# A wider weight ring for the last part of a decoder step, and its norm rows moved to another DMA queue

## Chip, cores and metric

One Trainium2 chip, all 8 cores, one launch; no core waits for another. The metric is the device time of the slowest core in microseconds (us), the median of several runs.

## The reference, cut to what matters

Two trunk layers, each a half-step SwiGLU FFN, a token mixer and a second half-step FFN: six sub-layers n = 0 to 5. Mixer n = 1 is attention (8 forgetting heads, 8 retention heads), mixer n = 4 a gated 3-tap convolution. Around every sub-layer:

```
h = x * (1 + sc) + sh            # adaLN rows of the sequence
y = sublayer(h)                  # FFN: silu(h W_a) * (h W_b), times W_out
x = layernorm(alpha * x + gate * y) * ln_g + ln_b
```

The prompt has 512 rows, and 8 samples have one row each. All is float32.

## The kernel before

**Rows.** Each core computes 68 rows of its own (64 of the prompt, 2 of halo, 2 samples). Sub-layer 0 and the keys and values of attention are computed for all 512 prompt rows on every core; from the output projection of attention on, a core has only its 68 rows, and the weights are what has to be moved.

**The weight stream.** All weights but adaLN's are one stream of 166 chunks of 128x2048 float32 (1 MB, about 1.05 million bytes), in the order of use (`STREAM`, L66 to L83). Chunks 47 to 50 are attention's output projection (`FREE_FROM` = 47), 51 to 83 the FFN n = 2 (`WIDE_FROM` = 51), 84 to 116 the FFN n = 3, 117 to 132 the convolution mixer n = 4, 133 to 165 the last FFN n = 5. SyncE loads a chunk into a raw slot (L468). ScalarE writes its high part `w_hi` (float32r, L1066), VectorE the rest `w_lo = raw - w_hi` (L1296), and TensorE makes three products of 512 columns in place of each one: hi x hi, hi x lo, lo x hi (L668). A chunk of the 68-row part costs 12 such matmuls. A raw slot is free again when `w_lo` of its chunk is written (event `lo_dve`), a pair `w_hi`/`w_lo` when TensorE has used it (event `w_used`).

**The rings.** `ring_slots` (L89) gives each chunk a raw slot and a pair: up to chunk 50 four slots and two pairs, from 51 on nine slots and three pairs. Five of the slots and the third pair lie where attention keeps its data. SyncE opens them by `slots_open` (L585 to L601): one after the last score (event `scored` = 8), three after the retention heads are joined and the first sample's output is made (`ret_cat_made`, `slot_out`), one after the joined heads are split (`cat_lo` = 2). So chunk 53 is loaded during attention, 54 to 57 after it, and chunk k from 58 on when `w_lo` of chunk k - 9 is written. `lead` says how many chunks ahead of TensorE the two splitting engines work.

**The norm rows.** Each sub-layer needs `m_gate`, `m_lng`, `m_lnb` for its own norm and `m_sc`, `m_sh` for the next input: one row each, copied to 66 or 68 partitions (some 272 KB each, 1.39 million bytes a set), with a small second copy for the two sample rows: 8 DMAs a set, 4 for the last one. They have one buffer, free when the norm before has written x (event `mods_free`, L1693). SyncE issues them in its one order with the weights: it comes to the first chunk of sub-layer n in its loop (L602 to L609), waits there for `mods_free`, issues the 8, and goes on with weights. On VectorE, `prepare(n, 0)` (L1647) waits for the whole set. It stands at group 4 of an FFN (8 chunks in) and at group 2 of the convolution mixer (4 chunks in); for n = 1 it stands ahead of the split of chunk 49. VectorE works in its written order, so every later `w_lo` is queued behind this wait.

**GpSimd** issues only the gathers of the paged cache (L622), the last one during attention; from there to the end it has nothing to do.

Of the kernel before, what the change touches and what calls it, by code (L numbers as in the profile page):

```python
# [19 lines left out]
D = 1024  # L20
# [3 lines left out]
NH = 8  # L24
# [11 lines left out]
SLOTS = 2  # L36
PR = HALO + OWN
ROWS = PR + SLOTS
# [7 lines left out]
NSUB = 6  # L46
# [36 lines left out]
NW = len(STREAM)  # L83
BIG = AT["in", EVEN, 4, 0]
FREE_FROM = AT["out", EVEN, 0, 0]
WIDE_FROM = AT["in", 2, 0, 0]


def ring_slots():  # L89

    raw, cut, last_raw, last_cut, plan = 0, 0, {}, {}, []
    for c in range(NW):
        nraw, ncut = (RAW_RING, 2) if c < WIDE_FROM else (RAW_RING + 5, 3)
        if c == WIDE_FROM:

            order = sorted(range(nraw), key=lambda s: (last_raw.get(s, NW) > FREE_FROM + 1, last_raw.get(s, -1)))
            cuts = sorted(range(ncut), key=lambda s: last_cut.get(s, -1))
        if c < WIDE_FROM:
            r, h = c % nraw, c % ncut
        else:  # L100
            r, h = order[(c - WIDE_FROM) % nraw], cuts[(c - WIDE_FROM) % ncut]
        plan.append((r, h, last_raw.get(r), last_cut.get(h)))
        last_raw[r], last_cut[h] = c, c
    return plan


RING = ring_slots()


def lead(c):  # L110

    return 1 if c + 1 < WIDE_FROM else 2

# [135 lines left out]
def build_step(nc, a, out):  # L249
# [7 lines left out]
    with ExitStack() as ctx:  # L257
# [36 lines left out]

        raw_at = [R_RAW + s * KB8 for s in range(RAW_RING)] + [R_ADA, R_ADA + KB8, R_G, R_G + KB8, R_ADA + 2 * KB8]
        raw = [put(f"raw{s}", [128, CHUNK], at) for s, at in enumerate(raw_at)]
# [106 lines left out]
        def ev(name):  # L403
            if name not in named:
                named[name] = ctx.enter_context(nc.semaphore(name))
            return named[name]
# [10 lines left out]

        raw_full = [ev(f"raw_full{s}") for s in range(len(raw))]
        ada_full = [ev(f"ada_full{s}") for s in range(ADA_RING)]
        row_stored = [ev(f"row_stored{u}") for u in range(4)]  # L420
        raw_uses = {}
        raw_count = []
        for r, *_ in RING:
            raw_uses[r] = raw_uses.get(r, 0) + 1
            raw_count.append(raw_uses[r])
        block = ctx.enter_context(nc.Block())
# [29 lines left out]
        def _(sp):  # L456
            next_w, slots_open = [0], [RAW_RING]

            def w_refill(c):

                while next_w[0] < NW:
                    k = next_w[0]
                    slot, _, before, _ = RING[k]
                    if before is None and slot >= slots_open[0] or before is not None and before > c + lead(c):
                        return
                    if before is not None:
                        sp.wait_ge(ev("lo_dve"), before + 1)
                    sp.dma_start(raw[slot][:, :], a["w_all"][k]).then_inc(raw_full[slot], 16)  # L468
                    next_w[0] += 1

# [100 lines left out]
            sp.wait_ge(ev("state_made"), SLOTS * 4)  # L571
            sp.dma_start(out["ret_slots"], new_state[:, :, :, :].rearrange("p s m e -> p (s m e)")).then_inc(ev("stored"), 16)
            def load_next(n):

                load_rows(m_sc, 3 * n + 4, "mods_in")
                load_rows(m_sh, 3 * n + 3, "mods_in")

            def load_norm(n):

                load_rows(m_gate, 3 * n + 2, "mods_in")  # L580
                for tile, name in ((m_lng, "ln_g"), (m_lnb, "ln_b")):
                    sp.dma_start(tile[0:ROWS, :], a[name][n].partition_broadcast(ROWS)).then_inc(ev("mods_in"), 16)


            sp.wait_ge(ev("scored"), NH)  # L585
            slots_open[0] = RAW_RING + 1
            w_refill(FREE_FROM)
            load_next(EVEN)
            sp.wait_ge(ev("ret_state_made"), 2)
            sp.dma_start(out["ret_prompt"], ret_state[:, :, :].rearrange("p m e -> p (m e)")).then_inc(ev("kv_stored"), 16)  # L590


            load_norm(EVEN)
            sp.wait_ge(ev("ret_cat_made"), 1)
            sp.wait_ge(ev("slot_out"), 1)
            slots_open[0] = RAW_RING + 4
            w_refill(FREE_FROM)
            sp.wait_ge(ev("cat_lo"), 2)
            sp.wait_ge(ev("kv_stored"), 16 * 3)
            slots_open[0] = RAW_RING + 5  # L600
            w_refill(FREE_FROM)  # L601
            for c in range(FREE_FROM, NW):  # L602
                w_refill(c)
                side, n, g, q = STREAM[c]
                if n > EVEN and (side, g, q) == ("in", 0, 0):
                    sp.wait_ge(ev("mods_free"), n - EVEN)
                    load_norm(n)
                    if n + 1 < NSUB:
                        load_next(n)  # L609
                if (side, n, g) == ("out", ODD, 0):  # L610
                    sp.wait_ge(ev("cu_made"), 2)
                    sp.dma_start(out["u"], cu[:, :]).then_inc(ev("stored"), 16)
            sp.wait_ge(ev("y_made"), 1)
            sp.dma_start(out["y"], x[0:ROWS, 0, :]).then_inc(ev("stored"), 16)
            sp.wait_ge(ev("stored"), 16 * 5)


        @block.gpsimd
        def _(pool):
# [37 lines left out]
            for s in range(SLOTS):  # L657
                pool.wait_ge(ev("k_read"), RUN // 2 * (s + 1))
                gather(a["cache_v"], pages[:, s, :, :].rearrange("p g c -> p (g c)"), s, f"v_in{s}")


        @block.tensor
        def _(pe):
# [7 lines left out]
            def weights(c):  # L671

                pe.wait_ge(ev("lo_dve"), c + 1)
                cut = RING[c][1]
                return lambda u, width: (w_hi[cut][:, u:u + width], w_lo[cut][:, u:u + width])
# [379 lines left out]
        def _(act):  # L1055
            next_cut = [0]

            def cut_until(last):

                while next_cut[0] <= min(last, NW - 1):  # L1060
                    c = next_cut[0]
                    slot, cut, _, before = RING[c]
                    act.wait_ge(raw_full[slot], 16 * raw_count[c])
                    if before is not None:
                        act.wait_ge(ev("w_used"), before + 1)
                    act.activation(w_hi[cut][:, :], raw[slot][:, :], ACT.Identity).then_inc(ev("hi_done"), 1)  # L1066
                    next_cut[0] += 1
# [219 lines left out]
        def _(dve):  # L1287
            next_cut = [0]

            def cut_until(last):  # L1290

                while next_cut[0] <= min(last, NW - 1):
                    c = next_cut[0]
                    slot, cut = RING[c][:2]
                    dve.wait_ge(ev("hi_done"), c + 1)
                    dve.tensor_tensor(w_lo[cut][:, :], raw[slot][:, :], w_hi[cut][:, :].bitcast(F32), ALU.subtract  # L1296
                                      ).then_inc(ev("lo_dve"), 1)
                    next_cut[0] += 1
# [542 lines left out]
```

## Time and profile before

| | us |
|---|---|
| median of 3 runs (1182.90 to 1184.03) | 1182.98 |
| the profiled execution, its own time | 1185.47 |
| its slowest core's span (core 6) | 1183.7 |
| the other cores' spans | 1164.3 to 1182.1 |

A span runs from a core's first to its last instruction; 1.8 us lie around it. The part with which the change deals begins at about 716 us (the last score of attention) and ends with the span. Times of rows are us from the start of the core's span.

### The profile page before, as it was taken

To read this page: it belongs to the slowest core of one execution; us is meant where nothing else is said; L and a number is where in the kernel's file an instruction comes from. 1 tells how busy PE (TensorE), PEld (TensorE's weight loads), DVE (VectorE), ACT (ScalarE), POOL (GpSimd) and SP (SyncE) were. 2 spreads that over 40 slices of the span, in tenths; PEclk is the share of its full clock that TensorE was granted. 3 is DMA by queue.
4 is the path that set the end of the run, shared out by engine and by line. 5 is a ranking of instruction groups with operands and counts; after the bars stand their busy time and mean duration, and the time that the engine had idled before them with its cause. 6 is when DMAs were issued, how large, how long until landed. Compare 5 with 4: busy or idle time off the path is not lost.

```text
span 1183.7 us, 11599 instructions; the slowest of 8 cores (1164.3 to 1183.7 us)
## 1 busy us (share of the span) xinstructions
PE 1047.4 (88%) x4721; PEld 677.9 (57%) x4721; DVE 727.7 (61%) x744; ACT 431.3 (36%) x409; POOL 42.5 (4%) x34
## 2 busy tenths in 40 slices
PE   5598999999999999969997799699978997667995
PEld 1265667766668666857884377355544554334663
DVE  0644455555552655474526583799886979488986
ACT  1212221122221122233225512366655665335773
POOL 0100000000000000054000100000000000000000
PEclk9789999999999999979999755899989998778998
DMA  8988875277772585803236523699999997956990
GB/s 237 324 306 267 294 286 213 73 285 286 285 290 102 195 294 212 269 36 114 72 107 214 204 91 117 235 266 353 342 342 280 341 341 288 264 190 220 340 362 22
DMA packets 41317, 276.96 MB, mean 234 GB/s; under 512 B 5589, under 2 KB 5973, under 8 KB 10033
## 3 DMA queue, kind: packets, MB, share of 16 engines
q1 hardware_dynamic: 40625, 267.77, 65.6%
q0 software_dynamic: 640, 8.45, 1.8%
q8 instruction: 37, 0.61, 0.2%
q14 instruction: 15, 0.12, 0.0%
HBM read 274.76 MB, written 1.44 MB: 233 GB/s over the span
## 4 chain that ended last, share of the span: by engine, by line
PE 59%; DMA 19%; DVE 14%; ACT 4%; issue 2%; POOL 1%; SPq 1%; DVEq 0%; ACTq 0%
PE ps L668 45%; DMA raw<-w_all 12%; PE ps L689 6%; DVE w_lo L1296 5%; ACT w_hi L1066 3%; DMA m_sh<-mods 2%; DMA ada_w<-w_ada 2%; DMA e_lnb<-ln_b 1%; PE ps L902 1%; PE ps L713 1%; DMA const<-t_const 1%; PE ps L926 1%; POOL h_rows L639 1%; DMA mods<-mod_row 1%; PE ps L698 1%
## 5 line engine op out<-in xcount | busy, mean ns | idle before, releaser
L1296 DVE TENSOR_TENSOR w_lo<-raw,w_hi 128x2048 fp32r<-128x2048 f32 x166 | 378.9, 2290 | 303.9 <-ACT w_hi L1066 289.7
L1066 ACT ACTIVATE w_hi<-raw 128x2048 fp32r<-128x2048 f32 x166 | 317.1, 1913 | 362.0 <-PE ps L668 306.1
L668 PE MATMUL ps<-w_hi,h_hi 128*68 128x512 f32 (+1 forms) x416 | 168.6, 405 | 26.5 <-DVE w_lo L1296 23.4
L668 PE MATMUL ps<-w_hi,h_lo 128*68 128x512 f32 (+1 forms) x416 | 166.6, 400 | 0.0
L668 PE MATMUL ps<-w_lo,h_hi 128*68 128x512 f32 (+1 forms) x416 | 166.3, 400 | 0.0
L668 PE MATMUL ps<-h_hi,w_hi 128*128 128x512 f32 x384 | 159.0, 414 | 1.4 <-DVE h_lo L1335 1.4
L668 PE MATMUL ps<-h_lo,w_hi 128*128 128x512 f32 x384 | 151.3, 394 | 0.0
L668 PE MATMUL ps<-h_hi,w_lo 128*128 128x512 f32 x384 | 151.1, 393 | 0.0
L668 PEld LDWEIGHTS ps<-h_hi,w_hi 128*128 128x128 f32 x384 | 73.0, 190 | 69.4 <-issue 54.5
L668 PEld LDWEIGHTS ps<-w_hi,h_hi 128*68 128x68 f32 (+1 forms) x416 | 63.7, 153 | 63.0 <-DVE w_lo L1296 24.3
L689 PE MATMUL ps<-ada_w,cond_act 128*32 128x512 f32 x576 | 78.9, 623 | 6.2 <-DMA ada_w<-w_ada 6.2
L668 PEld LDWEIGHTS ps<-w_lo,h_hi 128*68 128x68 f32 (+1 forms) x416 | 63.7, 153 | 34.6 <-issue 2.2
L668 PEld LDWEIGHTS ps<-h_lo,w_hi 128*128 128x128 f32 x384 | 72.9, 190 | 16.5
L668 PEld LDWEIGHTS ps<-w_hi,h_lo 128*68 128x68 f32 (+1 forms) x416 | 63.9, 154 | 30.6 <-issue 1.9
L668 PEld LDWEIGHTS ps<-h_hi,w_lo 128*128 128x128 f32 x384 | 73.2, 191 | 13.3
L668 PE MATMUL ps<-w_hi,g_hi 128*128 128x512 f32 x176 | 69.5, 395 | 0.2
L668 PE MATMUL ps<-w_lo,g_hi 128*128 128x512 f32 x176 | 69.3, 394 | 0.0
L668 PE MATMUL ps<-w_hi,g_lo 128*128 128x512 f32 x176 | 69.3, 394 | 0.0
L668 PE MATMUL ps<-w_hi,hid_hi 128*68 128x512 f32 x148 | 59.9, 405 | 6.1 <-DVE w_lo L1296 5.9
L668 PE MATMUL ps<-w_hi,hid_lo 128*68 128x512 f32 x148 | 59.6, 403 | 0.0
L668 PE MATMUL ps<-w_lo,hid_hi 128*68 128x512 f32 x148 | 59.3, 401 | 0.0
L1107 ACT ACTIVATE silu_big<-ps 128x512 f32<-128x512 f32 x22 | 13.1, 597 | 94.4 <-PE ps L668 94.4
(270 smaller groups left out, 1016.0 us busy)
## 6 DMA issues: line engine op xcount, KB each, us to landing
raw<-w_all SPq DMA_DIRECT2D x166, 1024.0 KB, 17.4
ada_w<-w_ada SPq DMA_DIRECT2D x72, 1024.0 KB, 7.9
x<-x_in SPq DMA_DIRECT2D x4, 512.0 KB, 10.8
m_lng<-ln_g SPq DMA_DIRECT2D x5, 272.0 KB
m_lnb<-ln_b SPq DMA_DIRECT2D x5, 272.0 KB
m_gate<-mods SPq DMA_DIRECT2D x5, 264.0 KB
decay<-t_decay SPq DMA_DIRECT2D x1, 1088.0 KB, 8.4
m_sc<-mods SPq DMA_DIRECT2D x4, 264.0 KB
```

The costliest lines, as they stand in the source:

```text
L639: pool.tensor_tensor(row, x[:, j, w], (e_scp if j else e_sc0)[:, w], ALU.mult).then_inc(ev("scaled"), 1)
L668: mm = pe.matmul(into, l, r, start=first and step == 0, stop=final and step == 2)
L689: mm = pe.matmul(into[32 * u:32 * u + 32, :], cond_act[:, i % 2 * 4 + u, :], ada_w[i % ADA_RING][:, u, :], start=i % 2 == 0 and (u > 0 or ...
L698: mm = pe.transpose(ps[:, bank + half, t * 128:(t + 1) * 128], h_rows[n][j % len(h_rows[n])][:, (4 * half + t) * 128:(4 * half + t + 1) * ...
L713: mm = pe.matmul(ps[:, 2 * (g % 2) + u, :], cst(sel), ada_sums[g % 2][:, :], start=True, stop=True)
L902: mm = pe.matmul(ps[:, 4 + h % 2, j * ROWS:(j + 1) * ROWS], kr_t[half_of(h), h // 2, j * 128:(j + 1) * 128], qr_t[half_of(h), h // 2, :], ...
L926: mm = pe.matmul(ps[0:ROWS, 6, columns], probs_t[h % 2][:, j, :], vf_tok[:, j, columns], start=j == 0, stop=j == TT - 1)
L1066: act.activation(w_hi[cut][:, :], raw[slot][:, :], ACT.Identity).then_inc(ev("hi_done"), 1)
L1107: act.activation(silu_big[:, u, :], ps[:, first_bank + 2 * u, :], ACT.Silu).then_inc(ev("silu"), 1)
L1296: dve.tensor_tensor(w_lo[cut][:, :], raw[slot][:, :], w_hi[cut][:, :].bitcast(F32), ALU.subtract).then_inc(ev("lo_dve"), 1)
```

## The change

- The raw ring has 11 slots from chunk 53 on in place of nine. The new ones lie where attention keeps the order matrix (`R_T`) and the decay table (`R_T + KB8`). Slots are opened one by one: chunk 53 after `scored` = 8, 54 after `decayed` = 8, 55 after `ret_made` = 8 and the store of the samples' state, 56 and 57 after `slot_out` = 1, 58 and 59 after `cat_lo` = 2. From chunk 60 on a chunk waits for `w_lo` of the one 11 before it. At most 8 loads are in flight (a semaphore for each).
- The third pair is used from chunk 49 on in place of 51, and the splits run two chunks ahead from there.
- The norm rows (with `load_next` for n = 2, `load_norm` for n = 1 and all later sets) are issued by GpSimd. SyncE no longer waits for `mods_free`, and its store of `u` waits for chunk 144's turn.

```diff
+RAW_SLOTS = 11
+FLIGHT = 8
+FIRST_SLOTS = (3, 0, 1, 2, 3, 0, 4, 5, 6, 7, 8, 9, 10)
...
+def raw_slot(c):
+
+    k = c - FREE_FROM
+    if k < 0:
+        return c % RAW_RING
+    while k >= len(FIRST_SLOTS):
+        k -= RAW_SLOTS
+    return FIRST_SLOTS[k]
+
+
+def before_in_slot(c):
+
+    k = c - FREE_FROM
+    return c - RAW_RING if k < 6 else None if k < len(FIRST_SLOTS) else c - RAW_SLOTS
+
+
+def cut_set(c):
+
+    return c % 2 if c < FREE_FROM else ((1, 0, 2)[(c - FREE_FROM) % 3])
+
+
+def before_in_set(c):
+
+    k = c - FREE_FROM
+    return c - 2 if k < 2 else None if k == 2 else c - 3
 
 
 def lead(c):
 
-    return 1 if c + 1 < WIDE_FROM else 2
+    return 1 if c + 1 < FREE_FROM + 2 else 2
...
-        raw_at = [R_RAW + s * KB8 for s in range(RAW_RING)] + [R_ADA, R_ADA + KB8, R_G, R_G + KB8, R_ADA + 2 * KB8]
+        raw_at = [R_RAW + s * KB8 for s in range(RAW_RING)] + [R_ADA, R_T + KB8, R_T, R_G, R_G + KB8, R_ADA + KB8, R_ADA + 2 * KB8]
...
+            def load_chunk():
+
+                k = next_w[0]
+                if before_in_slot(k) is not None and before_in_slot(k) >= 0:
+                    sp.wait_ge(ev("lo_dve"), before_in_slot(k) + 1)
+                if k >= FREE_FROM + 6:
+                    sp.wait_ge(*landed(k - FLIGHT))
+                sp.dma_start(raw[raw_slot(k)][:, :], a["w_all"][k]).then_inc(landed(k)[0], 16)
+                next_w[0] += 1
 
             def w_refill(c):
 
-                while next_w[0] < NW:
-                    k = next_w[0]
-                    slot, _, before, _ = RING[k]
-                    if before is None and slot >= slots_open[0] or before is not None and before > c + lead(c):
-                        return
-                    if before is not None:
-                        sp.wait_ge(ev("lo_dve"), before + 1)
-                    sp.dma_start(raw[slot][:, :], a["w_all"][k]).then_inc(raw_full[slot], 16)
-                    next_w[0] += 1
...
             sp.wait_ge(ev("scored"), NH)
-            slots_open[0] = RAW_RING + 1
-            w_refill(FREE_FROM)
-            load_next(EVEN)
+            load_upto(7)
+            sp.wait_ge(ev("decayed"), NH)
+            load_upto(8)
+            sp.wait_ge(ev("ret_made"), NH)
+            sp.wait_ge(ev("slots_stored"), 16)
+            load_upto(9)
             sp.wait_ge(ev("ret_state_made"), 2)
             sp.dma_start(out["ret_prompt"], ret_state[:, :, :].rearrange("p m e -> p (m e)")).then_inc(ev("kv_stored"), 16)
-
-
-            load_norm(EVEN)
-            sp.wait_ge(ev("ret_cat_made"), 1)
             sp.wait_ge(ev("slot_out"), 1)
-            slots_open[0] = RAW_RING + 4
-            w_refill(FREE_FROM)
+            load_upto(11)
             sp.wait_ge(ev("cat_lo"), 2)
+            load_upto(13)
             sp.wait_ge(ev("kv_stored"), 16 * 3)
-            slots_open[0] = RAW_RING + 5
-            w_refill(FREE_FROM)
-            for c in range(FREE_FROM, NW):
-                w_refill(c)
-                side, n, g, q = STREAM[c]
-                if n > EVEN and (side, g, q) == ("in", 0, 0):
-                    sp.wait_ge(ev("mods_free"), n - EVEN)
-                    load_norm(n)
-                    if n + 1 < NSUB:
-                        load_next(n)
-                if (side, n, g) == ("out", ODD, 0):
+            stored_u = AT["in", ODD + 1, 0, 0]
+            while next_w[0] < NW:
+                if before_in_slot(next_w[0]) == stored_u:
                     sp.wait_ge(ev("cu_made"), 2)
                     sp.dma_start(out["u"], cu[:, :]).then_inc(ev("stored"), 16)
+                load_chunk()
             sp.wait_ge(ev("y_made"), 1)
             sp.dma_start(out["y"], x[0:ROWS, 0, :]).then_inc(ev("stored"), 16)
-            sp.wait_ge(ev("stored"), 16 * 5)
+            sp.wait_ge(ev("stored"), 16 * 4)
...
+            def load_rows(tile, v):
+
+                w = slice(v * D, (v + 1) * D)
+                pool.dma_start(tile[0:PR, :], mods[0, w].partition_broadcast(PR)).then_inc(ev("mods_in"), 16)
+                pool.dma_start(tile[PR:ROWS, :], mods[1:3, w]).then_inc(ev("mods_in"), 16)
+
+            def load_next(n):
+
+                load_rows(m_sc, 3 * n + 4)
+                load_rows(m_sh, 3 * n + 3)
+
+            def load_norm(n):
+
+                load_rows(m_gate, 3 * n + 2)
+                for tile, name in ((m_lng, "ln_g"), (m_lnb, "ln_b")):
+                    pool.dma_start(tile[0:ROWS, :], a[name][n].partition_broadcast(ROWS)).then_inc(ev("mods_in"), 16)
+
+
+            pool.wait_ge(ev("scored"), NH)
+            load_next(EVEN)
+            pool.wait_ge(ev("ret_state_made"), 2)
+            load_norm(EVEN)
+            for n in range(EVEN + 1, NSUB):
+                pool.wait_ge(ev("mods_free"), n - EVEN)
+                load_norm(n)
+                if n + 1 < NSUB:
+                    load_next(n)
...
-                    slot, cut, _, before = RING[c]
-                    act.wait_ge(raw_full[slot], 16 * raw_count[c])
-                    if before is not None:
+                    slot, cut, before = raw_slot(c), cut_set(c), before_in_set(c)
+                    act.wait_ge(*landed(c))
+                    if before is None:
+                        act.wait_ge(ev("slot_out"), SLOTS)
+                    elif before >= 0:
```

## Rows read from the trace of the kernel before

**Rows 1.** Spans and mean granted clock of single cores.

```profile
core 0: 1182.1 us, clock 0.917
...
core 6: 1183.7 us, clock 0.916
```

**Rows 2.** The page: chain that ended last, shares of the span by line.

```profile
PE ps L668 45%; DMA raw<-w_all 12%; PE ps L689 6%; DVE w_lo L1296 5%; ACT w_hi L1066 3%; DMA m_sh<-mods 2%; DMA ada_w<-w_ada 2%; DMA e_lnb<-ln_b 1%; PE ps L902 1%; PE ps L713 1%; DMA const<-t_const 1%; PE ps L926 1%; POOL h_rows L639 1%; DMA mods<-mod_row 1%; PE ps L698 1%
```

**Rows 3.** Waits of core 6 from 640 us on: us in total, times, longest.

```profile
ACT w_hi L1066 <- DMA raw<-w_all: 43.3, 39, 8.7
...
DVE w_lo L1296 <- DMA m_sh<-mods: 13.9, 1, 13.9
...
DVE m_gate L1650 <- DMA m_sh<-mods: 5.2, 1, 5.2
```

**Rows 4.** Line L1066 in three stretches of core 6, last row core 0: ns, first and last start.

```profile
L1066 ACT ACTIVATE w_hi<-raw x21: 1902/1918/1923, 1106.9 to 1163.0; 128x2048 fp32r<-128x2048 f32 x21
...
L1066 ACT ACTIVATE w_hi<-raw x25: 1902/1917/1923, 791.0 to 864.0; 128x2048 fp32r<-128x2048 f32 x25
...
L1066 ACT ACTIVATE w_hi<-raw x22: 1904/1918/1922, 916.1 to 980.0; 128x2048 fp32r<-128x2048 f32 x22
...
L1066 ACT ACTIVATE w_hi<-raw x25: 1902/1917/1921, 792.6 to 865.9; 128x2048 fp32r<-128x2048 f32 x25
```

**Rows 5.** Timeline of ScalarE: start, us, instruction, idle before it.

```profile
904.22 1.92 ACT L1066 ACTIVATE w_hi<-raw 128x2048 fp32r<-128x2048 f32 x1 [0.64 <-PE ps L668]
...
916.12 1.91 ACT L1066 ACTIVATE w_hi<-raw 128x2048 fp32r<-128x2048 f32 x1 [8.67 <-DMA raw<-w_all]
```

**Rows 6.** Timeline of SyncE's queue: start, us, DMA issued.

```profile
776.95 0.69 SPq L509 DMA_DIRECT2D m_gate<-mods  x1
...
884.49 0.39 SPq L509 DMA_DIRECT2D m_gate<-mods  x1
...
889.85 110.73 SPq L468 DMA_DIRECT2D raw<-w_all  x33
1000.62 0.38 SPq L509 DMA_DIRECT2D m_gate<-mods  x1
```

**Rows 7.** Timeline of VectorE in four places.

```profile
773.00 1.22 DVE L1693 TENSOR_TENSOR x<-x,m_lnb 68x1024 f32<-68x1024 f32 x1
...
801.05 0.68 DVE L1650 TENSOR_SCALAR m_gate<-m_gate 68x1024 f32<-68x1024 f32 x1
...
913.86 0.69 DVE L1650 TENSOR_SCALAR m_gate<-m_gate 68x1024 f32<-68x1024 f32 x1 [5.19 <-DMA m_sh<-mods]
...
1027.01 4.49 DVE L1296 TENSOR_TENSOR w_lo<-raw,w_hi 128x2048 fp32r<-128x2048 f32 x2 [13.85 <-DMA m_sh<-mods]
```

**Rows 8.** Stretches: busy us of PE, PEld, DVE, ACT, POOL; PEclk, DMA share, GB/s.

```profile
760.00:776.00 16.00, 9.11 (x32) 5.19 (x32) 15.69 (x18) 5.74 (x6) 0.00 (x0) 0.68 0.46 152
...
776.00:800.00 24.00, 23.40 (x107) 14.23 (x108) 21.99 (x17) 17.82 (x18) 0.00 (x0) 1.00 0.94 269
800.00:868.00 68.00, 65.69 (x288) 37.67 (x286) 58.60 (x42) 45.96 (x36) 0.00 (x0) 1.00 0.99 346
...
884.00:900.00 16.00, 16.00 (x75) 9.70 (x74) 14.82 (x12) 13.03 (x12) 0.00 (x0) 1.00 0.85 246
900.00:916.00 16.00, 10.87 (x48) 6.41 (x47) 8.87 (x9) 5.27 (x7) 0.00 (x0) 0.88 1.01 303
```

**Rows 9.** Timeline of VectorE at the output projection.

```profile
750.46 2.29 DVE L1296 TENSOR_TENSOR w_lo<-raw,w_hi 128x2048 fp32r<-128x2048 f32 x1 [5.19 <-ACT w_hi L1066]
```

**Rows 10.** GpSimd's gathers L622; issue to landing of them, of line L468 (742 to 770), of lf_past.

```profile
L622 POOL DMA_INDIRECT pages<-cache_v,page_rows x2: 932/950/969, 691.2 to 705.4; - x2
...
DMA to landing us min/median/max: 8.4/10.2/13.3
...
DMA to landing us min/median/max: 6.7/7.8/12.8
...
DMA to landing us min/median/max: 3.4/3.6/3.8
```

More of the change, by code:

```diff
@@ L83 @@
 NW = len(STREAM)
-BIG = AT["in", EVEN, 4, 0]
 FREE_FROM = AT["out", EVEN, 0, 0]
[L86 to L107, printed above, removed]
+RAW_SLOTS = 11
[16 more added lines that the diff above has]
+    return c - 2 if k < 2 else None if k == 2 else c - 3
 def lead(c):
-    return 1 if c + 1 < WIDE_FROM else 2
+    return 1 if c + 1 < FREE_FROM + 2 else 2
 def column_positions(core):
@@ L293, in build_step @@
         (logf, fg_raw, fg_hi, fg_lo, b_fg, stats, moments, rstd, centre, q_slot, conv_old, conv_w, page_ids, page_f, page_sel, page_rows) = small.values()
-        raw_at = [R_RAW + s * KB8 for s in range(RAW_RING)] + [R_ADA, R_ADA + KB8, R_G, R_G + KB8, R_ADA + 2 * KB8]
+        raw_at = [R_RAW + s * KB8 for s in range(RAW_RING)] + [R_ADA, R_T + KB8, R_T, R_G, R_G + KB8, R_ADA + KB8, R_ADA + 2 * KB8]
+        assert len(raw_at) == RAW_SLOTS
         raw = [put(f"raw{s}", [128, CHUNK], at) for s, at in enumerate(raw_at)]
@@ L416, in late, with landed @@
             return ev(name), (2 * TT * n if n <= EVEN else 4 * TT + 2 * (n - EVEN - 1)) + k
-        raw_full = [ev(f"raw_full{s}") for s in range(len(raw))]
+        def landed(c):
+            return ev(f"raw_full{c % FLIGHT}"), 16 * (c // FLIGHT + 1)
         ada_full = [ev(f"ada_full{s}") for s in range(ADA_RING)]
         row_stored = [ev(f"row_stored{u}") for u in range(4)]
[L421 to L425, printed above, removed]
         block = ctx.enter_context(nc.Block())
@@ L456, in _, with load_upto @@
         def _(sp):
-            next_w, slots_open = [0], [RAW_RING]
-            def w_refill(c):
-                while next_w[0] < NW:
-                    k = next_w[0]
-                    slot, _, before, _ = RING[k]
-                    if before is None and slot >= slots_open[0] or before is not None and before > c + lead(c):
-                        return
-                    if before is not None:
-                        sp.wait_ge(ev("lo_dve"), before + 1)
-                    sp.dma_start(raw[slot][:, :], a["w_all"][k]).then_inc(raw_full[slot], 16)
-                    next_w[0] += 1
+            next_w = [0]
+            def load_chunk():
[6 more added lines that the diff above has]
+                next_w[0] += 1
+            def w_refill(c):
+                while next_w[0] < FREE_FROM + 6 and before_in_slot(next_w[0]) <= c + 1:
+                    load_chunk()
+            def load_upto(k):
+                while next_w[0] < FREE_FROM + k:
+                    load_chunk()
             def ada_load(i):
@@ L571, in _ @@
             sp.wait_ge(ev("state_made"), SLOTS * 4)
[L572 to L582, printed above, removed]
@@ L585, in _ @@
-            sp.wait_ge(ev("scored"), NH)
-            slots_open[0] = RAW_RING + 1
-            w_refill(FREE_FROM)
-            load_next(EVEN)
+            sp.dma_start(out["ret_slots"], new_state[:, :, :, :].rearrange("p s m e -> p (s m e)")).then_inc(ev("slots_stored"), 16)
+            sp.wait_ge(ev("scored"), NH)
+            load_upto(7)
[3 more added lines that the diff above has]
+            sp.wait_ge(ev("slots_stored"), 16)
@@ L611, in _ @@
                     sp.wait_ge(ev("cu_made"), 2)
                     sp.dma_start(out["u"], cu[:, :]).then_inc(ev("stored"), 16)
+                load_chunk()
             sp.wait_ge(ev("y_made"), 1)
             sp.dma_start(out["y"], x[0:ROWS, 0, :]).then_inc(ev("stored"), 16)
-            sp.wait_ge(ev("stored"), 16 * 5)
+            sp.wait_ge(ev("stored"), 16 * 4)
         @block.gpsimd
@@ L673, in weights @@
                 pe.wait_ge(ev("lo_dve"), c + 1)
-                cut = RING[c][1]
+                cut = cut_set(c)
                 return lambda u, width: (w_hi[cut][:, u:u + width], w_lo[cut][:, u:u + width])
@@ L1293, in cut_until @@
                     c = next_cut[0]
-                    slot, cut = RING[c][:2]
+                    slot, cut = raw_slot(c), cut_set(c)
                     dve.wait_ge(ev("hi_done"), c + 1)
```

## The prediction, made before the changed kernel was run

> **What bounds the kernel now.** I read the spans of the cores first: cores 6 and 0 are the slowest, 1.6 us apart, both at a granted TensorE clock of 0.92 [rows 1]. The chain that ended last lies mostly on matmuls, yet 12% of it is weights landing (`raw<-w_all`) and 2% a norm row landing (`m_sh<-mods`) [rows 2]: the two transfers that this change touches. The waits say where. After attention ScalarE waits 43.3 us in 39 pieces for weights, and VectorE twice for the norm rows, 13.9 and 5.2 us [rows 3].
>
> A wait of ScalarE isn't yet lost time, so I measure the loss by pace. In the last FFN nobody waits for weights: 20 steps from one `w_hi` to the next take 56.1 us, 2.81 us a chunk. In the FFN n = 2, 24 steps (chunks 60 to 84) take 73.0 us, at 2.81 they would take 67.4: 5.6 lost. In n = 3, 21 steps (96 to 117) take 63.9 for 59.0: 4.9 lost. In both the pace is 3.04 us a chunk, that of the memory. On core 0 the 24 steps take 73.3 us, so it isn't core 6 alone [rows 4]. Between them chunk 96 is split 11.9 us after chunk 95 in place of 2.8: 9.1 lost [rows 5]. Weights so cost core 6 5.6 + 9.1 + 4.9 = 19.6 us. The 5.2 us wait for rows lies inside the 9.1.
>
> Why chunk 96? SyncE issued a set of norm rows at 884.49 and came to the next weights only at 889.85 [rows 6]; those weights then stood behind the rows on the same DMA engines. The third loss is in the convolution mixer: VectorE stands 13.9 us, until 1027.0, at the wait of `prepare(4, 0)`, with splits queued behind it and TensorE behind these [rows 7].
>
> **The change, part by part.**
>
> *Two more raw slots.* After attention the DMA engines have time: from 760 to 776 they are 46% busy [rows 8], since the ring is full while VectorE makes the norm. Chunks 62 and 63 now go into this gap, and every later wait for weights has two chunks of cover more. The slots cost nothing in themselves, as the two areas are dead by then; chunks 54 and 55 start some 20 us earlier, in a stretch in which nothing waits for them.
>
> *The rows beside the weights, not ahead of them.* The price of a set in the present order comes from the stretches. At 800 to 868 the core moves 346 GB/s. At 776 to 800, with a set in it, 269: 77 x 24 = 1.85 MB missing, and 1.39 MB of what moved was rows, so the weights lost 3.24 MB or 9.4 us. For the next set (884 to 916, at 246 and 303): 2.29 + 1.39 = 3.68 MB, 10.6 us [rows 8]. By bytes alone a set would take 1.39 MB / 346 GB/s = 4.0 us. These are the bounds for the new queue, whose rows no trace shows: 4.0 and 10.6; I take 8, nearer the measured one, because the copies stay the same.
>
> The Trainium skill (DMA: Bandwidth & Descriptors, "Why a DMA increments its semaphore by 16 and not by 1") says that a copy issued by SyncE runs on the largest number of DMA engines up to 16 that divides its row count, always the lowest-numbered: 11 for 66 rows and 4 for 68. From GpSimd it may run on all 16, or on consecutive ones from a moving start. By that rule one engine has 17 + 17 + 3 x 6 = 52 row copies a set now, and 25 to 29 after; an estimate by it is 10.6 x 29/52 = 5.9 us a set. No row of this profile shows the single engines.
>
> *Do the weights then keep up?* I walk the stream. `w_lo` of chunk 53 ends at 774.22 + 2.29 = 776.5 [rows 7, 9] and frees the slot of chunk 64; with 6.7 us to landing [rows 10] it is there at 783. From there on a chunk takes 3.04 us and each set 8. Chunk 84 lands at 783 + 8 + 61 = 852, and without loss it is needed at 791.0 + 24 x 2.81 = 858.4: in time. The norm and the first chunks of n = 3 take 40.2 us as now (864.0 to 904.2 [rows 4, 5]), so chunk 95 is due at 898.6 and 97 at 904.2; it lands at 852 + 13 x 3.04 + 8 = 899.5: in time. Chunk 117 lands at 960.3, due at 960.3: just in time. At 10.6 a set, 5.2 us would stay lost. I take the middle, 2.6, and book 17 of the 19.6 us. The last FFN loses nothing now and gains nothing. The granted clock is 1.00 at 800 to 868 and 0.88 at 900 to 916 [rows 8]; I book nothing for a clock that stands higher without stalls.
>
> *When do the rows come?* Say a set lands T us after `mods_free`. GpSimd is idle and goes at once. It takes about 0.95 us for an issue [rows 10] against 0.3 to 0.7 on SyncE, so the 8 take 7.6 us, from which nobody else suffers, as its queue holds nothing else. SyncE is rid of 3 us of issuing a set and of its wait for `mods_free`; its queue holds weights alone, and these wait for their slot only. `prepare` comes 12.5 us after the set's issue in the mixer (1000.62 to 1027.01 - 13.85), 24.2 in n = 3 (884.49 to 913.86 - 5.19), 26.8 after `mods_free` (774.22) in n = 2 [rows 6, 7], and I take 24 for n = 5, whose wait stands at the same group as in n = 3. On SyncE T is 26.4 in the mixer and 29.4 in n = 3. On GpSimd the low bound is 7.6 for the issues and 3.4 for the shortest landing of a small gather: 11. The high bound is SyncE's longest with the issues added, 37. A gather of 2 MB lands in 8.4 to 13.3 us [rows 10], and rows no longer stand behind the five or so chunks queued before them, though they share the engines with them: I take 7.6 + 13.3 = 21. Then only the mixer still waits, 8 us for 13.9: 6 gained.
>
> *The third pair two chunks earlier.* At chunk 49 VectorE stands 5.2 us for `w_hi`, which waits for its pair [rows 9]. With the third pair it could begin up to 5.2 us earlier. But `prepare(1, 0)` stands ahead of it, and its rows need 4 issues of GpSimd, 3.8 us, against some 1.4 of SyncE; and the split of chunk 51 moves ahead of the norm, 2.3 us of VectorE. Bounds: 2 us gained, 2 lost; I take 1 gained, as one split fewer then stands behind the norm.
>
> **Sum.** 17 + 6 + 1 = 24 us. The profiled execution took 1185.5, so 1161.5; it stands 2.5 above the median of the runs, so 1159. This is case A. With the bounds of its terms (the weights 14.4 to 19.6, the rows 0 to 8 for a T of 26 to 18, the pair -2 to 2) it reaches from 1153 to 1171. A measurement tells about 0.2%, 2.4 us, from no change.
>
> **The rivals.**
>
> B, *all waits vanish*: the rows land within 12.5 us and the sets cost the weights 6 us or less. For it: GpSimd's gathers land in 8 to 13 us. Against: they had the DMA engines nearly to themselves. 19.6 + 13.9 + 1 = 34.5: 1149.
>
> C, *the queue makes no difference*: the rows take the same time of the same DMA engines, 10.6 us a set, and land as late as now. Then the weights gain 14.4, the mixer nothing, and in n = 3 the 5.2 us wait for rows, now hidden in the wait for weights, comes out. 14.4 + 1 - 5.2 = 10.2: 1173. The Trainium skill (DMA: Bandwidth & Descriptors, "Issuing engines are not separate DMA queues") says just that all issuers' DMAs run on the same 16 engines and interleave, and that a second issuer saves only issue time. The trace agrees as far as the engines are full both in stretches with rows and in those without (0.94 to 1.01 [rows 8]); it doesn't show the two queues side by side.
>
> D, *slower: the rows starve*. SyncE's queue has up to 8 MB waiting at all times, and if a DMA engine serves GpSimd's ring rarely, the set lands late, and VectorE stands at `prepare` in its order, with all splits behind it. The waits sum to 4T - 87.5 over the four sets; now they are 13.9, and the rest of the change gives 18: it turns slower from T = 30 on. At T = 37 (the high bound) the waits sum to 60.5, 46.6 more than now, against 18: 1183 + 28.6, some 1211. For it: T is 26 to 29 now with the rows in turn. Against: rows of their own queue no longer follow the chunks queued ahead of them.
>
> E, *nothing moves*: the two cores of a pair ask for more memory than there is, and what one stage gives the next takes. 346 GB/s in place of 374 (1.05 MB in 2.81 us) is the sign that memory is short. But the gap at 760 to 776 and the mixer leave room. 1183.
>
> **How the numbers follow.** A 0.46, B 0.17, C 0.17, D 0.13, E 0.07. Faster by over 0.2%: A, B and C, 0.80. Within 0.2%: E, 0.07. Slower: D, 0.13. The range leaves out D, E and the edge of B: 1148 to 1180. The likeliest case's own range is 1153 to 1171.
>
> **What the changed profile would show.** Chunks 60 to 84 and 96 to 117 at 2.81 us a chunk, and ScalarE's waits for `raw<-w_all` well below 43 us: the ring is right. No jump at chunk 96. VectorE's wait for `m_sh<-mods` in the mixer at about 8 us, and none at `m_gate` in n = 2 and n = 3: T is right; a wait of 14 or more there, or waits in three FFNs, is D. GpSimd issues of about 1 us each. If the two paces stay at 3.04 with full DMA engines, the sets or the memory cost more than I took. The prediction is wrong if the mixer's wait grows, or if weights are waited for in the last FFN.

## The result, and the profile after

The changed kernel takes 1166.38 us (median of 4 runs, 1165.81 to 1168.82), the kernel before beside it on the same chip 1183.51 (4 runs, 1182.90 to 1186.89): a ratio of 0.9852 with a 95% interval of 0.983 to 0.9874, 17.1 us less. Forecast were 24 us and 1159 (1148 to 1180). (Where a few runs of a comparison were lengthened by a lower clock on half of the cores, times and ratios leave them out; `pair_late` kept too few runs for a ratio and is read by its profile alone, and of `no_rows` I read the stages of cores 0 to 5.) Every ratio is to the kernel before, timed beside it on the same chip. Its median differed by chip, from 1183.5 to 1189.0 us, so kernels are compared below by ratio and by stage.

The spans of the profiled execution, which took 1168.82:

```profile
core 0: 1162.2 us, clock 0.926
...
core 6: 1167.0 us, clock 0.924
core 7: 1159.1 us, clock 0.925
```

The chain that ended last no longer holds weights landing, 12% of it in [rows 2]; the norm rows still stand there with 2%:

```profile
PE ps L690 55%; PE ps L711 6%; DVE w_lo L1320 6%; DMA ada_w<-w_ada 2%; ACT w_hi L1090 2%; DMA m_sh<-mods 2%; DMA e_lnb<-ln_b 1%; PE ps L924 1%; DMA const<-t_const 1%; PE ps L948 1%; POOL h_rows L633 1%; PE ps L735 1%; PE ps L952 1%; DMA out_k<-kf_own 1%; DVE x L1691 1%
```

Waits of core 6 from 640 us on, in the form of [rows 3]. 43.3 us for weights have become 3.4, the wait at `m_gate` is gone, and the mixer's wait is 10.6 for 13.9. New is a wait of 2.7 for the rows of n = 1:

```profile
DVE w_lo L1320 <- DMA m_sh<-mods: 10.6, 1, 10.6
...
ACT w_hi L1090 <- DMA raw<-w_all: 3.4, 1, 3.4
...
DVE w_lo L1320 <- DMA m_lnb<-ln_b: 2.7, 1, 2.7
```

The two stretches of [rows 4], chunks 60 to 84 and 96 to 117, take 69.2 and 60.5 us in place of 73.0 and 63.9:

```profile
L1090 ACT ACTIVATE w_hi<-raw x25: 1904/1917/1924, 795.0 to 864.2; 128x2048 fp32r<-128x2048 f32 x25
its engine sat idle before it (us, times) until:
  PE ps L690: 11.8, 16
...
L1090 ACT ACTIVATE w_hi<-raw x22: 1904/1917/1922, 907.6 to 968.1; 128x2048 fp32r<-128x2048 f32 x22
its engine sat idle before it (us, times) until:
  PE ps L690: 10.8, 14
```

ScalarE now waits only for TensorE there. So 2.88 us a chunk is what the computation takes in these stretches, not 2.81. Chunk 96 follows chunk 95 after 3.1 us, where it was 11.9 [rows 5] (core 6):

```profile
904.49 1.92 ACT L1090 ACTIVATE w_hi<-raw 128x2048 fp32r<-128x2048 f32 x1 [0.65 <-PE ps L690]
...
907.61 1.90 ACT L1090 ACTIVATE w_hi<-raw 128x2048 fp32r<-128x2048 f32 x1
```

The stretches of [rows 8] with a set of rows in them move more (columns as there): 305 GB/s for 269, 295 for 246, 359 for 303. The one without stays at 340 for 346:

```profile
776.00:800.00 24.00, 22.92 (x105) 13.61 (x104) 22.26 (x17) 18.16 (x16) 4.10 (x8) 1.00 0.96 305
800.00:868.00 68.00, 67.20 (x301) 39.80 (x300) 61.96 (x43) 48.39 (x40) 0.00 (x0) 1.00 1.00 340
884.00:900.00 16.00, 15.86 (x74) 9.55 (x73) 14.89 (x12) 12.73 (x12) 2.56 (x5) 1.00 1.00 295
900.00:916.00 16.00, 15.82 (x72) 9.14 (x69) 15.15 (x15) 11.71 (x13) 0.00 (x0) 1.00 1.01 359
```

The mixer's set, on GpSimd's timeline and then on VectorE's: issued from 986.17, right after `mods_free`, and landed at 1011.85, 25.7 us later:

```profile
986.17 0.54 POOL L658 DMA_DIRECT2D m_gate<-mods  x1 [99.61 <-DVE x L1717]
...
989.78 0.51 POOL L659 DMA_DIRECT2D m_sh<-mods  x1
```

```profile
1011.85 2.29 DVE L1320 TENSOR_TENSOR w_lo<-raw,w_hi 128x2048 fp32r<-128x2048 f32 x1 [10.56 <-DMA m_sh<-mods]
```

**By stages.** I measure the tail, from the end of the second `h_lo` of the joined heads to the end of the span, cut at the starts of `w_hi` of single chunks. Means of the eight cores, us:

```
                tail   to 54  54-60  60-84  84-95  95-96  96-117  117-125  125-144  144-end
before         434.6    27.6   18.1   72.7   40.3   10.2    62.8     32.1     90.9     79.9
after          415.9    26.1   17.5   69.2   40.3    3.1    60.5     32.1     87.2     79.9
rows_only      418.8    27.6   18.1   69.2   40.3    3.1    61.0     32.2     87.5     79.9
ring_only      436.5    28.1   17.8   69.4   40.3    3.1    69.3     32.1     96.4     79.9
pair_late      417.9    27.5   18.2   69.2   40.3    3.1    60.5     32.1     87.0     79.9
no_rows        405.9    26.5   17.1   69.2   40.3    3.1    60.5     32.1     77.2     79.8
rows_even      425.5    27.7   18.2   69.3   40.3    5.1    63.9     32.1     89.1     79.8
rows_act       450.8    27.5   20.5   77.3   42.0    3.1    71.0     33.9     94.0     81.3
act_even       426.4    27.5   23.6   69.2   45.9    2.8    60.6     37.7     79.3     79.9
late_prepare   407.0    26.5   17.1   69.2   40.3    3.1    60.5     32.1     78.3     79.9
late_first_sp  409.8    28.9   17.6   69.2   40.3    3.1    60.5     32.1     78.2     79.9
late_nine      410.1    27.6   18.3   69.2   40.2    3.1    60.5     32.1     79.1     79.9
late_both      407.4    27.0   17.2   69.2   40.3    3.1    60.5     32.1     78.1     79.9
late_both_even 407.9    27.1   17.3   69.2   40.2    3.1    60.8     32.1     78.2     79.9
```

On core 6 the tail fell from 438.4 to 415.5, by 22.9 us against 24 booked; in the mean of the cores by 18.7, for core 6 had the longest tail before, 3.8 over the mean. The span of core 6 fell by only 16.7, because the part ahead of the tail ended at 745.3 on it in the profile before and at 751.6 after. The change didn't cause that: from the last gather of attention to the start of the tail the cores take 39.2 to 39.5 us in the mean in every profile here, before and after. The mean start of the tail lies between 739.3 and 744.8, single cores up to 11 us off it, and in 8 of the 14 profiles the slowest core is the one that starts its tail last.

### The profile page after: what moved, and what is told of

Same layout as the page of the kernel before. It is cut to its first block, busy times and chain, and to the rows that moved or that the text cites. A ratio compares the mean times of both kernels' runs of the same rounds, so it can differ in the third digit from the quotient of the medians.

```text
span 1167.0 us, 11709 instructions; the slowest of 8 cores (1156.7 to 1167.0 us)
## 1 busy us (share of the span) xinstructions
PE 1034.9 (89%) x4721; PEld 673.7 (58%) x4721; DVE 728.7 (62%) x744; ACT 430.7 (37%) x409; POOL 61.9 (5%) x70
## 4 chain that ended last, share of the span: by engine, by line
PE 69%; DVE 16%; DMA 7%; ACT 4%; issue 2%; POOL 1%; SPq 1%; DVEq 0%; ACTq 0%
PE ps L690 55%; PE ps L711 6%; DVE w_lo L1320 6%; DMA ada_w<-w_ada 2%; ACT w_hi L1090 2%; DMA m_sh<-mods 2%; DMA e_lnb<-ln_b 1%; PE ps L924 1%; DMA const<-t_const 1%; PE ps L948 1%; POOL h_rows L633 1%; PE ps L735 1%; PE ps L952 1%; DMA out_k<-kf_own 1%; DVE x L1691 1%
## 5 line engine op out<-in xcount | busy, mean ns | idle before, releaser
L690 PE MATMUL ps<-w_hi,h_hi 128*68 128x512 f32 (+1 forms) x416 | 167.0, 402 | 22.5 <-DVE w_lo L1320 19.0
L711 PE MATMUL ps<-ada_w,cond_act 128*32 128x512 f32 x576 | 78.9, 623 | 10.2 <-DMA ada_w<-w_ada 10.2
L690 PEld LDWEIGHTS ps<-h_lo,w_hi 128*128 128x128 f32 x384 | 72.9, 190 | 16.6
```

Of the source, the lines that this page charges most:

```text
L690: mm = pe.matmul(into, l, r, start=first and step == 0, stop=final and step == 2)
L711: mm = pe.matmul(into[32 * u:32 * u + 32, :], cond_act[:, i % 2 * 4 + u, :], ada_w[i % ADA_RING][:, u, :], start=i % 2 == 0 and (u > 0 or ...
```

## The experiments

**The parts alone.** `rows_only` is the kernel before with SyncE's `load_next` and `load_norm` taken out and the new GpSimd block put in; ring and pair as before.

> The kernel before with only its norm rows issued by GpSimd; nine raw slots, third pair from chunk 51. If the ring is what kept the weights coming (my theory), weights are still waited for: chunks 60 to 84 above 70 us, and a gain over the kernel before of 6 to 11 us (the jump at chunk 96 shorter, the mixer's wait for rows 10 to 11 in place of 13.9 us). If the rows' queue is what counts (rival), the gain is 15 us or more and ScalarE waits under 10 us for weights. If neither part works alone, under 3 us.

Measured: 1168.90 us, ratio 0.9839 (0.9799 to 0.9879); tail 418.8, 15.8 of the 18.7 us. With nine slots chunks 60 to 84 already take 69.2 and chunk 96 comes after 3.1. That is the rival's case and not my theory's. Waits of its slowest core:

```profile
DVE w_lo L1305 <- DMA m_sh<-mods: 12.2, 1, 12.2
...
ACT w_hi L1075 <- DMA raw<-w_all: 11.0, 10, 1.4
```

`ring_only` is the changed kernel with the rows back on SyncE, at the same place relative to TensorE's chunks as before, hence behind two more chunks:

```diff
+            sets = list(range(EVEN + 1, NSUB))
             while next_w[0] < NW:
+                if sets and (before_in_slot(next_w[0]) or 0) > AT["in", sets[0], 0, 0] + 2:
+                    n = sets.pop(0)
+                    sp.wait_ge(ev("mods_free"), n - EVEN)
+                    load_norm(n)
+                    if n + 1 < NSUB:
+                        load_next(n)
```

> The changed kernel with its norm rows back on SyncE, in order with the weights as before; 11 slots and the early third pair stay. My theory: the two more slots cover most of the weights' waits, 9 to 13 us gained over the kernel before, with the mixer's wait for rows still 13 to 15 us and a wait for rows or weights of 3 to 8 us at chunk 96. Rival (the queue counts): under 6 us gained, with the jump at chunk 96 near 10 us. Rival (the ring is all): 16 us or more gained.

Measured: ratio 1.0013 (0.9985 to 1.0041): nothing, where my theory had 9 to 13 us. The weights are hardly waited for any more, but the rows are, longer than before:

```profile
DVE w_lo L1312 <- DMA m_sh<-mods: 21.5, 1, 21.5
...
DVE m_gate L1666 <- DMA m_sh<-mods: 9.5, 2, 9.2
...
ACT w_hi L1082 <- DMA raw<-w_all: 6.6, 6, 1.8
```

The set of n = 3 is issued by SyncE from 880.57 on, three of its issues stand 2.6 to 3.0 us each, and it lands at 913.9, 33.3 us later, where it took 29.4 before:

```profile
860.12 20.40 SPq L472 DMA_DIRECT2D raw<-w_all  x6
880.57 0.70 SPq L523 DMA_DIRECT2D m_gate<-mods  x1
...
882.63 2.63 SPq L523 DMA_DIRECT2D m_sc<-mods  x1
885.31 2.79 SPq L524 DMA_DIRECT2D m_sc<-mods  x1
888.13 3.02 SPq L523 DMA_DIRECT2D m_sh<-mods  x1
```

So with the longer ring in the same queue the rows landed later, and chunks 96 to 117 took 69.3 us in place of 62.8. The ring gained nothing with the rows in its queue; how little it gains without them the next run shows.

`pair_late` is the changed kernel with the third pair from chunk 51 on, as before:

```diff
-    return c % 2 if c < FREE_FROM else ((1, 0, 2)[(c - FREE_FROM) % 3])
+    return c % 2 if c < FREE_FROM + 4 else ((2, 1, 0)[(c - FREE_FROM - 4) % 3])
```

> The changed kernel with the third pair used from chunk 51 on, as before; ring and rows as changed. From the end of the split of the joined heads to chunk 54's split the changed kernel takes 26.1 us (mean of cores), the kernel before 27.6. If the early pair is what gained this, this kernel takes 27.6 or more and its time is 1 to 3 us above the changed one; if the pair gains nothing and the rows of n = 1 cost nothing, 26.1 and the same time.

Measured: tail 417.9 against 415.9, all of the 2.0 us ahead of chunk 60. The early pair is worth 2.0, and what is left for the two slots is 0.9 (418.8 less 417.9), less than the cores of one profile differ from each other (the tails of `rows_only` lie between 417.7 and 421.2).

`no_rows` leaves out of the computation the loads of the norm rows of n = 2 to 5, which then run on the rows of n = 1; the loop in GpSimd's block is gone.

> The changed kernel without the loads of the norm rows for n = 2 to 5 (the rows of n = 1 are used again, so these sub-layers' scaling and norm are computed with other rows). It measures what the rows still cost. My theory: the mixer's wait of 9 to 12 us goes and nothing else does, as no weights are waited for: 9 to 11 us below the changed kernel. Rival (the rows still hold up the weights somewhere): 14 us or more below. Rival (the time goes to another wait): under 5 us.

Measured: ratio 0.9769 (0.9708 to 0.9829); tail 405.9, and all of the 10.0 us from the mixer (77.2 for 87.2). Between chunks 60 and 125 nothing changes: in the changed kernel the rows take nothing from the weights that is waited for.

**Why did the rows cost so much on SyncE?** Two theories: their place in the queue, or their shape. The trace holds a sign of the shape: the times at which the set's semaphore steps. For the set of n = 2 I counted the steps, on the slowest core of each profile:

```
              queue     copies of (rows)                  DMAs  steps  first to last step
before        SyncE     3 x 66, 3 x 2, 2 x 68               8     55   777.8 to 798.1
rows_even     SyncE     3 x 64, 6 x 2, 2 x 80              11     98   779.8 to 794.9
rows_act      ScalarE   3 x 66, 3 x 2, 2 x 68               8     55   775.2 to 810.1
act_even      ScalarE   3 x 64, 6 x 2, 2 x 80              11     98   776.7 to 793.8
after         GpSimd    3 x 66, 3 x 2, 2 x 68               8    128   781.4 to 795.7
```

From SyncE and ScalarE 55 is 3 x 12 + 3 x 3 + 2 x 5, and 98 is 3 x 16 + 6 x 3 + 2 x 16. The Trainium skill (DMA: Bandwidth & Descriptors, "Why a DMA increments its semaphore by 16 and not by 1") says that a DMA from SyncE or ScalarE first adds 16 - k at once and then 1 for each of its k engines, k being the largest divisor of the row count up to 16: 11, 2, 4, 16 and 16 for 66, 2, 68, 64 and 80 rows. The counts agree with it to the last step. So from SyncE and ScalarE nearly the same bytes lie on 11 or 4 of the 16 DMA engines, or on all.

From GpSimd each DMA gives 16 steps, the copies of 2 rows too, so there the steps don't tell how far the data are spread. The sizes of the DMA packets in the trace do: a row is a packet of 4096 bytes, a row of a weight chunk one of 8192. How many packets of 4096 bytes were under way at once:

```
              queue     copies   window (us)       mean    most
before        SyncE     uneven   781 to 785        10.2      13
before        SyncE     uneven   787 to 793         4.1       6
rows_even     SyncE     even     784 to 790        16.4      19
after         GpSimd    uneven   781 to 783        13.8      16
after         GpSimd    uneven   785 to 793         3.7       8
rows_act      ScalarE   uneven   793 to 807         1.1       4
```

On SyncE the uneven rows go through some 11 and then some 4 DMA engines, and GpSimd spreads the same copies over more than that, nearly as widely as the even ones. A packet doesn't say which engine carries it.

`rows_even` changes the shape and leaves the queue: the kernel before, with copies of 64 + 2 rows and 80 for 68 (the tiles have 128 partitions).

```diff
-                sp.dma_start(tile[0:PR, :], mods[0, w].partition_broadcast(PR))...
+                sp.dma_start(tile[0:64, :], mods[0, w].partition_broadcast(64))...
+                sp.dma_start(tile[64:PR, :], mods[0, w].partition_broadcast(PR - 64))...
...
-                    sp.dma_start(tile[0:ROWS, :], a[name][n].partition_broadcast(ROWS))...
+                    sp.dma_start(tile[0:80, :], a[name][n].partition_broadcast(80))...
```

> The kernel before, rows still on SyncE in their old place, but each copy cut so that it goes to 64 partitions (and 2 and 2), or 80 for ln_g and ln_b, in place of 66 or 68. Theory S (the copies burden a few DMA engines, and chunks behind them wait for these): the jump at chunk 96 falls from 10 to 3 to 5 us, chunks 60 to 84 from 72.7 to 70 or less, and the time by 8 us or more. Theory Q (standing in one queue is what costs): the jump stays at 8 us or more and the time within 4 us of the kernel before.

Measured: 1178.28 us, ratio 0.989 (0.986 to 0.9921), tail 425.5: 9.1 of the 15.8 us that moving them gains, with more bytes and three more issues a set. Chunk 96 comes after 5.1 in place of 10.2, while 96 to 117 still takes 63.9 for 60.5.

```profile
ACT w_hi L1073 <- DMA raw<-w_all: 26.5, 22, 5.4
...
DVE w_lo L1303 <- DMA m_sh<-mods: 12.7, 1, 12.7
```

`rows_act` changes the queue and leaves the shape: the kernel before, the sets of n = 2 to 5 issued by ScalarE behind its first `silu_a` of the sub-layer.

```diff
                         act.activation(silu_a[:, g % 2, :], ps[0:ROWS, g % 2, 0:GW], ACT.Silu)...
+                        if g == 0:
+                            load_set(n)
```

> The kernel before with the rows of n = 2 to 5 issued by ScalarE after its first silu of the sub-layer (3 to 4 us after mods_free): another queue, the same copies as SyncE's. Theory Q: as good as with GpSimd, 14 us or more gained over the kernel before less 1 us a sub-layer of issuing on ScalarE, jump at chunk 96 near 3 us. Theory S (uneven copies cost wherever SyncE or ScalarE issue them): jump at chunk 96 of 6 us or more, weights waited for, and under 8 us gained.

Measured: 1205.73 us, ratio 1.0148 (1.0115 to 1.0182), slower than before: neither theory had this. No wait for weights is left on its slowest core, and chunk 96 comes after 3.1, against theory S, but the rows land late, against theory Q: issued from 774.54 to 778.6, and `m_gate` starts at 810.13, 35.6 us after the first issue.

```profile
774.54 0.53 ACTq L1228 DMA_DIRECT2D m_gate<-mods  x1
...
777.99 0.63 ACTq L1229 DMA_DIRECT2D m_sh<-mods  x1
```

```profile
810.13 0.69 DVE L1665 TENSOR_SCALAR m_gate<-m_gate 68x1024 f32<-68x1024 f32 x1 [8.15 <-DMA m_sh<-mods]
```

```profile
DVE w_lo L1311 <- DMA m_sh<-mods: 17.4, 1, 17.4
DVE m_gate L1665 <- DMA m_sh<-mods: 17.0, 2, 8.8
```

So the same uneven copies cost different things in the two queues. In SyncE's own queue they hold up the chunks behind them. In ScalarE's queue they hold up no chunk, but from 793 to 807 only 1.1 of their packets are under way on average, beside those of the weights, and they land 35.6 us after the first issue.

`act_even` has both: ScalarE's queue and the copies of 64, 2 and 80 rows.

> The kernel with the rows of n = 2 to 5 on ScalarE's queue, now with copies to 64 (and 2 and 2) or 80 partitions. If it was the few burdened DMA engines that made that kernel slow (a set landed some 35 us after its issue), a set lands within 25 us, the waits at m_gate in n = 2 and n = 3 fall from 8 us to under 2, and the tail from 450.8 us to 425 or less. If it was ScalarE's issuing or the second queue itself, the tail stays above 440.

Measured: 1175.56 us, ratio 0.9923 (0.99 to 0.9946), tail 426.4. The rows of n = 2 land in 18.5 us where they took 35.6, and only two waits for rows are left on its slowest core:

```profile
DVE w_lo L1312 <- DMA m_sh<-mods: 5.2, 1, 5.2
DVE w_lo L1312 <- DMA m_lnb<-ln_b: 5.2, 1, 5.2
```

It stays 7.6 us behind `rows_only`, as ScalarE issues 11 copies, 5.3 us in which it splits nothing: 54 to 60, 84 to 95 and 117 to 125 each take 5.5 us more, 16.6 in all, and the mixer gives back 8.2 of them:

```profile
775.34 0.49 ACTq L1228 DMA_DIRECT2D m_gate<-mods  x1
...
780.32 0.28 ACTq L1230 DMA_DIRECT2D m_sh<-mods  x1
780.69 3.71 ACT L1061 ACTIVATE w_hi<-raw 128x2048 fp32r<-128x2048 f32 x2 [4.46 <-issue]
```

**The wait that is left.** In `late_prepare` the mixer prepares its norm two groups later, by when the rows are there:

```diff
-                        if g >= 2:
-                            prepare(n, g - 2)
+                        for step in {4: (0, 1), 5: (2, 3)}.get(g, ()):
+                            prepare(n, step)
```

> The changed kernel with the mixer's prepare steps moved from groups 2 to 5 to groups 4 and 5, so that the wait for the rows of n = 4 comes some 11 us later. If the mixer's wait is what is left of the rows' price, as the run without them says: the wait under 1 us, 8 to 10 us below the changed kernel (tail of 406 to 408 us). Rival (three preparation steps then delay the convolution by as much): under 5 us.

Measured: 1158.11 us, ratio 0.973 (0.9706 to 0.9754), tail 407.0: with the rows loaded within 1.1 of `no_rows`. Of the rows' waits these remain, the first for n = 1:

```profile
DVE w_lo L1320 <- DMA m_lnb<-ln_b: 3.8, 1, 3.8
...
DVE y_weighted L1676 <- DMA m_sh<-mods: 0.6, 1, 0.6
```

`late_first_sp` is `late_prepare` with the rows of n = 1 back on SyncE, under a semaphore of their own.

> The same with the rows of n = 1 back on SyncE, under a semaphore of their own. If the wait of 2 to 3 us at prepare(1, 0) comes from GpSimd's path, it goes and the stretch from the joined heads to chunk 54 shortens by 1 to 2 us more. If it comes from the weights that now land in the same stretch, nothing changes or it gets longer.

Measured: 1160.35 us, ratio 0.9752 (0.9727 to 0.9776), whose interval overlaps that of `late_prepare`; tail 409.8, 2.8 worse, and on the slowest core the wait for them is 6.1 in place of 3.8. That the way over GpSimd causes this wait is refuted. What makes it longer on SyncE wasn't tried.

`late_nine` is `rows_only` with the edit of `late_prepare`.

> The kernel before with its rows on GpSimd and the mixer's prepare steps in groups 4 and 5: nine raw slots, third pair from chunk 51. What the ring and the early pair add, once no wait for rows is left: if weights then begin to be waited for (no pause in the mixer any more in which the ring fills), tail of 412 us or more against 407.0 with 11 slots and the early pair; if only the pair counts, 409 to 410.

Measured: 1159.98 us, ratio 0.9795 (0.9773 to 0.9816); tail 410.1. Ring and pair together are worth 3.1 us here and 2.9 with the wait in the mixer (418.8 less 415.9): nearly the same, 2.3 and 2.1 of it ahead of chunk 60.

`late_both` also moves the steps of n = 1 behind the splits of chunks 49 and 50:

```diff
-                prepare(EVEN, g)
+                for step in {1: (0,), 2: (1, 2), 3: (3,)}.get(g, ()):
+                    prepare(EVEN, step)
```

> The changed kernel with late steps in the mixer and, for n = 1, the wait for the rows behind the splits of chunks 49 and 50 in place of ahead of them. The wait of 3.8 us goes, and the tail falls from 407.0 to 405 to 406 us. If the norm then waits as long for its rows as VectorE did, or prepare's steps are late, 407.

Measured: 1157.17 us, ratio 0.9763 (0.9741 to 0.9785); tail 407.4. The wait is gone and nothing is gained, a miss. My reading, not tried by itself, is that VectorE's steps for the norm now stand nearer to it, where TensorE waits for VectorE in any case.

`late_both_even` is `late_both` with the even copies on GpSimd.

> The same with the copies to 64 (and 2 and 2) or 80 partitions on GpSimd's queue. If GpSimd's DMAs are spread well already, a set lands as before, 18 to 26 us after its first issue, and the time is the same within 0.2%; if they aren't, it lands some 5 us earlier, with no change of the time, as nothing waits for it any more. More issues (11 a set) could make it later for n = 1: 0 to 1 us slower.

Measured: 1158.20 us, ratio 0.9775 (0.9753 to 0.9797); tail 407.9. On GpSimd even shapes bring nothing: the sets of n = 2, 3 and 4 land 22.5, 27.5 and 27.1 us after their first issue, in `late_both` 18.0, 24.8 and 24.8 (each on its slowest core). `late_prepare` and `late_both` beat both kernels, and their intervals overlap.

## Why the prediction was right in its range, and where its steps were not

The 24 us booked stand beside 22.9 on core 6, but the terms behind them missed in both directions. By stages core 6 gained 16.0 on the weights, 4.8 from chunk 125 to 144, where the mixer's wait stands, and 2.3 ahead of chunk 60; booked were 17, 6 and 1.

- *What bounds.* Right: weights and norm rows. The loss of 19.6 us was overstated by 3.6, as 2.81 us a chunk came from the last FFN, where some chunks take 3.1 us that take 3.5 to 3.7 in n = 2 and 3; most likely because it has no next input to prepare. At 2.88 it was 3.8 + 8.8 + 3.4 = 16.0 on core 6, and all of it is gained.
- *Two more raw slots.* This step failed. I let the cover come from the ring and walked the stream with it; nine slots with the rows off SyncE's queue reach the same 69.2, 3.1 and 61.0 (`rows_only`), and the ring alone gains nothing (`ring_only`). What paid was my second item, the rows.
- *The price of a set.* Taken as 8 us between 4.0 and 10.6. By the method of [rows 8], weights at 340 GB/s: 35 x 24 us = 0.84 MB missing in the first stretch and 1.39 of rows make 2.23 MB, 6.6 us; 45 x 16 us less 19 x 16 us = 0.42 MB and 1.39 make 1.81 MB, 5.3 us in the second. I took too much. The prediction's estimate of 5.9 stands between the two, but it rests on a count of row copies on one engine that no run shows. In `no_rows` nobody is faster for want of the sets.
- *When the rows come.* Mis-sized and misread. T was to count from `mods_free`, but the 26.4 and 29.4 us put down for SyncE, and the 12.5 and 24.2 us to `prepare`, count from its first issue. In the mixer SyncE came to `mods_free` 2.9 us late: the last step of the norm ended at 997.74 (first row), while the issue stood at 1000.62 [rows 6], since a chunk whose slot came free late was ahead of it. So T was 29.3 there, and `prepare` came after 15.4 us, not 12.5. In the changed kernel the norm ended at 985.87 (second row), GpSimd issued at 986.17, and T is 26.0, not 21. 26.0 less 15.4 is the wait of 10.6 that is left: 3.3 us went for 6 booked. Had T been 21, the wait would have been 5.6 and not 8; the two errors partly cancel. And 2.9 of the 3.3 us come from issuing at once: from first issue to landing a set takes 25.7 us from GpSimd and took 26.4 from SyncE. GpSimd's issues took 0.51 to 0.54 us, not 0.95, so the 8 are out in 4.1; the landing took the rest, 21.6. VectorE's timeline in the two kernels:

```profile
996.52 1.22 DVE L1693 TENSOR_TENSOR x<-x,m_lnb 68x1024 f32<-68x1024 f32 x1
```

```profile
984.65 1.22 DVE L1717 TENSOR_TENSOR x<-x,m_lnb 68x1024 f32<-68x1024 f32 x1
```

- *The third pair.* Booked 1, measured 2.0 (`pair_late`), the upper bound. The 2.7 us wait at `prepare(1, 0)` is there as foreseen.
- *Nothing moves in the last FFN.* Right, 79.9 in both (from chunk 144 on).
- *The rivals.* B is wrong for this kernel, but its state is within reach: 407.0 in `late_prepare`. C's result, no difference of the queue, is wrong. The Trainium skill (DMA: Bandwidth & Descriptors, "Issuing engines are not separate DMA queues") says that a second issuer saves issue time only; here the measurement decides otherwise, as the same copies from GpSimd gain 1.6% and from ScalarE lose 1.5%. D, rows that starve, doesn't happen on GpSimd, where T stays below 30, and does on ScalarE's queue: T is 35.6 there and the time 1205.7, where I had put 1211 for T = 37. Its consequence was right, late rows with all splits behind them. Another queue alone doesn't cause it: from ScalarE's queue the even copies land in 18.5 us (`act_even`). It takes the few DMA engines of the uneven copies as well, which I had written down and not put to D.
- *From tail to time.* The sum was read off core 6 alone, which had the longest tail; in the mean of the cores 22.9 us are 18.7. The metric fell by 17.1. The rest is within the spread of the cores' starts, for which the sum had no term.

**Left open.** Which DMA engines carry the rows the trace doesn't show, only how many. Of the 15.8 us that leaving SyncE gains, 9.1 are shown to be shape; that the other 6.7 are SyncE's order and issue time is argued from the 2.9 us above and was not tried by itself. The two slots' own 1 us is within the scatter.

## What to carry to other kernels

Bytes alone don't price small copies among large ones; here it counted how many DMA engines they use and whether they stand in the queue of the large ones. Give them a row count that divides well, or a queue that spreads them, and compare both alone. A longer ring in the same queue brought the rows later here, so take such copies out of it before you lengthen it. When a wait for data is left and the data can't come sooner, move its first use, here two lines for 9 us.

## What the runs showed of the hardware

- A set of 8 copies with 66, 2 and 68 rows steps its semaphore 55 times from SyncE and ScalarE, 128 times from GpSimd.
- Of the uneven copies some 4 row packets were under way at once from SyncE's queue (4.1 on average from 787 to 793 us), of the even ones 16.4, and of the uneven ones from GpSimd 13.8 at their start.
- The same set, n = 2, took from its first to its last step 14.3 us from GpSimd, 20.2 from SyncE with the weights and 34.9 from ScalarE beside SyncE's weights; with even copies 15.1 from SyncE and 17.1 from ScalarE.
- GpSimd issued plain copies in 0.51 to 0.54 us, its gathers in 0.95 [rows 10]; three issues of SyncE in `ring_only` stood 2.6 to 3.0 us each.
